# Unrolling TensorE's loop over head pairs, with other orders of weight splits, transposes and exponentials

## What was changed

TensorE's loop over the head pairs is written out as four passes in a row; the other engines keep their loops. TensorE starts the first unit of a pass once the exponentials of the pass before are done, and waits for the copies of the attention output ahead of the second unit. The rows of the eight samples of three groups lie side by side (24 columns), so that q, k and v take one transpose each in one bank, where nine in three banks stood; the scratch tensor in DRAM is laid out by groups. Single parts of the gate's unit stand between the transposes of v. ScalarE takes the first two exponentials ahead of the last two copies and the cast of the second gate unit behind all four, and VectorE splits that unit's weights later. At the end of a pass VectorE splits the next unit's weights ahead of the first sample dots, where it did so between the two.

```diff
 
-GATE_FIRST = 4
 GATE_PARTS = ((2, 2), (2, 1), (2, 1), (1, 1))
-TB_PER_T = 30
+TB_PER_T = 28
 TAP_SLOTS = (3, 3, 3, 4, 4, 4, 5, 5, 3, 3, 3, 3, 3)
 
 
@@ -197,13 +196,14 @@
         mod_mask, at = place("mod_mask", [P, P], F32, at)
 
         at = QR
-        qk, at = place("qk", [P, 6, T], F32, at)
+        TQ = TP + G * TS
+        qk, at = place("qk", [P, 6, TQ], F32, at)
         square, at = place("square", [P, 2, T], F32, at)
         rstd, at = place("rstd", [P, 2, T], F32, at)
-        v_feat, at = place("v_feat", [P, G, T], F32, at)
+        v_feat, at = place("v_feat", [P, G, TQ], F32, at)
         k_tok, at = place("k_tok", [P, NB, G, P], F32, at)
         v_tok, at = place("v_tok", [P, NB, G, P], F32, at)
-        new_tok, at = place("new_tok", [TS, 3, G, P], F32, at)
+        new_tok, at = place("new_tok", [G * TS, 3, P], F32, at)
         probs, at = place("probs", [P, 2, TP], F32, at)
         stat_rows, at = place("stat_rows", [32, P], F32, at)
         assert at <= QR + 4 * (KT * T + 2 * TS * AW)
@@ -298,7 +298,7 @@
             return a.rearrange("p (h c) -> p h c", h=2)
 
         gate_rows = nc.dram_tensor("gate_rows", [P, KT, T], F32).ap()
-        scratch = nc.dram_tensor("new_qkv", [3, TS, G, AW], F32).ap()
+        scratch = nc.dram_tensor("new_qkv", [3, G * TS, AW], F32).ap()
         stat_store = nc.dram_tensor("stat_store", [4 * HEADS, 4, P], F32).ap()
         row_in = mask[0:32, :].rearrange("p (a c) -> p a c", a=4)
 
@@ -549,7 +549,10 @@
                 return 6 + n % 2
 
             def project(i):
-                if i < 2:
+                if i == 0:
+                    if t2 or tt:
+                        pe.wait_ge(exp_done, cnt(16, 0))
+                elif i == 1:
                     pe.wait_ge(o_norm, cnt(2, 2))
                 elif i == 2:
                     pe.wait_ge(gate_copied, cnt(2, 2))
@@ -586,10 +589,10 @@
                     mm = pe.transpose(ps[:, nb, blk * P:(blk + 1) * P], src[:, blk * P:(blk + 1) * P], ident[:, :])
                 mm.then_inc(tb_full, 1)
 
-            def new_transposes(srcs):
+            def new_transposes():
                 nb = bank()
-                for g in range(G):
-                    mm = pe.transpose(ps[0:TS, nb, g * P:(g + 1) * P], srcs[:, g, TP:T], ident[:, :])
+                for n, rows_of in enumerate((qk[:, 0, TP:TQ], qk[:, G, TP:TQ], v_feat[:, 0, TP:TQ])):
+                    mm = pe.transpose(ps[0:G * TS, nb, n * P:(n + 1) * P], rows_of, ident[:, :])
                 mm.then_inc(tb_full, 1)
 
             def score(s):
@@ -646,14 +649,14 @@
             pe.wait_ge(v_done, cnt(3, 2))
             score(0)
             kv_transposes(v_feat[:, 0, :])
+            pe.wait_ge(v_done, cnt(3, 3))
+            gate_parts(1)
             kv_transposes(v_feat[:, 1, :])
-            new_transposes(qk[:, 0:G, :])
-            pe.wait_ge(v_done, cnt(3, 3))
+            gate_parts(1)
             kv_transposes(v_feat[:, 2, :])
-            new_transposes(qk[:, G:2 * G, :])
-            new_transposes(v_feat[:, :, :])
-            gate_parts(GATE_FIRST)
-            pe.wait_ge(tb_free, cnt(TB_PER_T, 19 + 2))
+            new_transposes()
+            gate_parts(2)
+            pe.wait_ge(tb_free, cnt(TB_PER_T, 17 + 2))
             for s in range(NB):
                 turn(s)
                 if s + 1 < NB:
@@ -730,18 +733,21 @@
             pe.wait_ge(head_ones_done, 1)
 
 
-            with pe.Fori(0, 2) as tt:
+            for tt in range(2):
                 for t2 in range(2):
                     qkv_pair(pe, unit, tt, t2)
-            pe.wait_ge(o_norm, 2 + 8)
 
             def tile(n, b, it):
 
                 pe.wait_ge(tile_free, at_(n + 1, b, it))
                 return pair(n % 2)
 
+            pe.wait_ge(exp_done, 4 * 16)
+
 
             for j in range(8):
+                if j == 1:
+                    pe.wait_ge(o_norm, 2 + 8)
                 unit(U_CGATE + j, 0, 0, tile(j, 0, 0), x_high, x_low).then_inc(unit_done, 1)
                 if j == 0:
                     pe.wait_ge(gate_copied, 2 + 8)
@@ -942,18 +948,19 @@
                     act.wait_ge(rows_free, cnt(1, 1))
                     copy_bank(k_tok[:, :, 0, :], P, 512, True).then_inc(tb_free, 1)
                     copy_bank(k_tok[:, :, 1, :], P, 512, True).then_inc(tb_free, 1)
-                next_cast(i)
+                if i < 8:
+                    next_cast(i)
                 done(U_QKV + PER_T * t2 + i, 2 * PER_T, tt)
                 if i < 6:
                     act.activation(halves(square[:, i % 2, :]), pair(i % 3), ACT.Square).then_inc(sq_done, 1)
                 else:
                     if i == 6:
-                        a = act.activation(halves(v_feat[:, 0, :]), pair(0), ACT.Copy)
+                        a = act.activation(halves(v_feat[:, 0, 0:T]), pair(0), ACT.Copy)
                     else:
                         n, vf = 2 * (i % 3), by_residue(v_feat[:, i - 6, 0:TP])
                         act.activation(vf[:, 0:HT // RES, :], ps[:, n, 0:HT].rearrange("p (j r) -> p j r", r=RES), ACT.Copy)
                         act.activation(vf[:, HT // RES:RJ, :], ps[:, n + 1, 0:TP - HT].rearrange("p (j r) -> p j r", r=RES), ACT.Copy)
-                        a = act.activation(v_feat[:, i - 6, TP:T], ps[:, n + 1, TP - HT:HT], ACT.Copy)
+                        a = act.activation(v_feat[:, 0, TP + (i - 6) * TS:TP + (i - 5) * TS], ps[:, n + 1, TP - HT:HT], ACT.Copy)
                     a.then_inc(v_done, 1)
                 if 1 <= i <= 6:
                     if i >= 3:
@@ -962,14 +969,10 @@
             copy_bank(k_tok[:, :, 2, :], P, 512, True).then_inc(tb_free, 1)
             copy_bank(v_tok[:, :, 0, :], P, 512, True).then_inc(tb_free, 1)
             copy_bank(v_tok[:, :, 1, :], P, 512, True).then_inc(tb_free, 1)
-            copy_bank(new_tok[:, 0, :, :], TS, G * P, True).then_inc(tb_free, 1)
-            copy_bank(v_tok[:, :, 2, :], P, 512, True).then_inc(tb_free, 1)
-            copy_bank(new_tok[:, 1, :, :], TS, G * P, True).then_inc(tb_free, 1)
-            copy_bank(new_tok[:, 2, :, :], TS, G * P, True).then_inc(tb_free, 1)
-
-            def exponent(s):
-
-                for n in range(4):
+
+            def exponent(s, parts=range(4)):
+
+                for n in parts:
                     hh, y = n // 2, n % 2
                     c0, c1 = (2 * P, 4 * P) if y else (0 if s else P, 2 * P)
                     col = y * 8 + hh * 4 + s
@@ -983,7 +986,11 @@
                 next_cast(9 + f)
                 act.activation(halves(gate_stage[:, f, :]), pair(2), ACT.Copy).then_inc(gate_copied, 1)
 
-            exponent(0)
+            exponent(0, (0, 1))
+            copy_bank(v_tok[:, :, 2, :], P, 512, True).then_inc(tb_free, 1)
+            copy_bank(new_tok[:, :, :], G * TS, 3 * P, True).then_inc(tb_free, 1)
+            exponent(0, (2, 3))
+            next_cast(8)
             for s in range(NB):
                 c0 = 0 if s else P
                 for hh in range(2):
@@ -1220,7 +1227,7 @@
                 dve.wait_ge(rs_done, cnt(6, i + 1))
                 gain = qk_gain[:, i:i + 1]
                 if i % G == 0:
-                    dve.scalar_tensor_tensor(halves(qk[:, i, :]), pair(i % 3), gain, halves(rstd[:, i % 2, :]),
+                    dve.scalar_tensor_tensor(halves(qk[:, i, 0:T]), pair(i % 3), gain, halves(rstd[:, i % 2, :]),
                                              ALU.mult, ALU.mult).then_inc(norm_done, 1)
                 else:
                     n, to, rs = 2 * (i % 3), by_residue(qk[:, i, 0:TP]), rstd[:, i % 2, :]
@@ -1228,10 +1235,10 @@
                                              rs[:, 0:HT].rearrange("p (j r) -> p j r", r=RES), ALU.mult, ALU.mult)
                     dve.scalar_tensor_tensor(to[:, HT // RES:RJ, :], ps[:, n + 1, 0:TP - HT].rearrange("p (j r) -> p j r", r=RES), gain,
                                              rs[:, HT:TP].rearrange("p (j r) -> p j r", r=RES), ALU.mult, ALU.mult)
-                    dve.scalar_tensor_tensor(qk[:, i, TP:T], ps[:, n + 1, TP - HT:HT], gain, rs[:, TP:T],
+                    dve.scalar_tensor_tensor(qk[:, i - i % G, TP + i % G * TS:TP + (i % G + 1) * TS], ps[:, n + 1, TP - HT:HT], gain, rs[:, TP:T],
                                              ALU.mult, ALU.mult).then_inc(norm_done, 1)
 
-            for i in range(9):
+            for i in range(8):
                 split(U_QKV + PER_T * t2 + i + 2, 2 * PER_T, tt)
                 if i < 6:
                     dve.wait_ge(sq_done, cnt(6, i + 1))
@@ -1241,8 +1248,7 @@
                                       ALU.subtract).then_inc(sq_split, 1)
                 if 1 <= i <= 6:
                     norm(i - 1)
-                if i < 8:
-                    taps(i)
+                taps(i)
 
             def maximum(s):
 
@@ -1257,6 +1263,7 @@
 
             maximum(0)
             taps(8)
+            split(U_QKV + PER_T * t2 + 8 + 2, 2 * PER_T, tt)
             for s in range(NB):
```

(26 more changed lines are left out.)

## The program it belongs to

```python
xn = rmsnorm(x, norm1_g)
q | k | v | glu_a | glu_b | gate_a | gate_c = xn @ w_in      # 1024 -> 3*1536 + 4*1024
q, k = rmsnorm per head of 64 (3 groups x 8 heads)
o_g = dilated window attention, group g = (window 128, 512, 2048; dilation 1, 4, 16)
attn = sum_g softmax_g(lse_g) * o_g                          # 8 heads x 64
c = silu(layernorm(causal depthwise conv, 31 taps, of glu_a * sigmoid(glu_b)))
merged = sigmoid(gate_a) * (attn @ w_attn_out) + sigmoid(gate_c) * (c @ w_conv_out)
h = x + merged @ w_o
y = h + relu(rmsnorm(h) @ w_ff1)**2 @ w_ff2                  # 1024 -> 4096 -> 1024
```

## Baseline

| | |
|---|---|
| Time, median of 3 (lowest to highest) | 1051.63 us (1049.58 to 1053.15) |
| The profiled execution: its own time, its span | 1053.37 us, 1051.6 us |
| TensorE matmuls (PE), busy | 1008.1 us, 96% |
| VectorE (DVE), busy | 602.4 us, 57% |
| ScalarE (ACT), busy | 434.2 us, 41% |
| GpSimd (POOL), busy | 140.9 us, 13% |
| TensorE in the chain that ended last | 88% |

### Profiler output for the unedited kernel

One profiled execution on the slowest core, in us unless ns is written; L12 is line 12 of the kernel. 1 busy time (PEld: TensorE's weight loads), 2 busy tenths in 40 slices (PEclk: granted clock), 3 DMA queues, 4 the chain that ended last, 5 costly groups with the idle time before them and its releaser, 6 DMA issues.

```text
span 1051.6 us, 21887 instructions
## 1 busy us (share of the span) xinstructions
PE 1008.1 (96%) x8334; PEld 978.7 (93%) x8334; DVE 602.4 (57%) x904; ACT 434.2 (41%) x712; POOL 140.9 (13%) x211
## 2 busy tenths in 40 slices
PE   2999999999989999999999999999999999999998
PEld 2899999899879989989988989999999999999998
DVE  3677789688668868967744454554432234443221
ACT  4433334644544463465731443354522124542221
POOL 4000010330240033036210031300000000000010
PEclk9999999999989999999999999999999999999999
DMA  6223586778579478656654222543444434344442
GB/s 184 81 82 98 174 268 214 189 244 293 169 178 347 134 195 280 223 132 172 184 163 172 88 66 80 162 149 125 144 139 131 148 122 150 122 147 132 159 140 70
DMA packets 173667, 169.58 MB, mean 161 GB/s; under 512 B 8506, under 2 KB 163418, under 8 KB 170887
## 3 DMA queue, kind: packets, MB, share of 16 engines
q1 hardware_dynamic: 163271, 138.49, 41.6%
q0 software_dynamic: 10320, 30.09, 10.5%
HBM read 159.19 MB, written 64.86 MB: 213 GB/s over the span
## 4 chain that ended last, share of the span: by engine, by line
PE 88%; ACT 3%; issue 2%; DMA 2%; DVE 2%; SPq 1%; POOL 1%; DVEq 0%; ACTq 0%
PE ps L690 79%; PE ps L630 2%; PE ps L617 1%; DMA w_raw<-in_w_in_dram 1%; DMA chan_rows<-in_norm_g_dram 1%; PE ps L579 1%; PE ps L586 1%; ACT w_high L1012 1%; POOL gate_a L1701 1%; PE ps L807 1%; PE ps L604 1%; PE ps L608 1%; PE ps L796 1%; ACT v_tok L929 0%; DVE conv L1195 0%
## 5 line engine op out<-in xcount | busy, mean ns | idle before, releaser
L1287 DVE TENSOR_TENSOR w_low<-w_raw,w_high 128x1024 fp32r<-128x1024 f32 x152 | 188.6, 1241 | 316.0 <-ACT w_high L1012 315.4
L1012 ACT ACTIVATE w_high<-w_raw 128x1024 fp32r<-128x1024 f32 x152 | 161.0, 1059 | 480.6 <-PE ps L690 461.6
L690 PE MATMUL ps<-x_high,w_high 128*128 128x260 f32 x1600 | 329.7, 287 | 7.7 <-issue 4.0
L690 PE MATMUL ps<-x_high,w_low 128*128 128x260 f32 x1600 | 323.7, 284 | 0.0
L690 PE MATMUL ps<-x_low,w_high 128*128 128x260 f32 x1600 | 323.0, 284 | 0.0
L690 PEld LDWEIGHTS ps<-x_high,w_high 128*128 128x128 f32 x1600 | 248.5, 190 | 13.4 <-issue 9.0
L690 PEld LDWEIGHTS ps<-x_high,w_low 128*128 128x128 f32 x1600 | 248.0, 190 | 0.0
L690 PEld LDWEIGHTS ps<-x_low,w_high 128*128 128x128 f32 x1600 | 247.8, 189 | 0.0
L1195 DVE SCALAR_TENSOR_TENSOR conv<-u_in,chan,conv x240 | 167.9, 746 | 9.4 <-DVE conv L1195 7.9
L690 PE MATMUL ps<-hid_high,w_high 128*128 128x260 f32 x512 | 103.7, 284 | 0.0
L690 PE MATMUL ps<-hid_high,w_low 128*128 128x260 f32 x512 | 103.1, 283 | 0.0
(11 more groups left out here) (245 smaller groups left out, 1048.8 us busy)
## 6 DMA issues: line engine op xcount, KB each, us to landing
w_raw<-in_w_in_dram SPq DMA_DIRECT2D x68, 512.0 KB, 4.4
w_raw<-in_w_ff_dram SPq DMA_DIRECT2D x64, 512.0 KB, 4.0
out_dram<-in_cache_v_dram SPq DMA_DIRECT2D x64, 256.0 KB, 7.9
out_dram<-in_cache_k_dram SPq DMA_DIRECT2D x64, 256.0 KB, 4.0
out_dram<-in_cache_k_dram SPq DMA_DIRECT2D x8, 1022.0 KB, 8.8
out_dram<-in_cache_v_dram SPq DMA_DIRECT2D x8, 1022.0 KB, 9.9
k<-in_cache_k_dram POOLq DMA_DIRECT2D x8, 512.0 KB, 9.0
q<-new_qkv POOLq DMA_DIRECT2D x8, 512.0 KB, 7.7
```

The lines of the kernel that those rows point to most:

```text
L690: mm = pe.matmul(out[:, h, :], w[:, k, n0:n0 + P], x[:, k0 + k, h * HT:(h + 1) * HT], start=(first and k == 0 and n == 0), stop=(last and ...
L1012: act.activation(w_high[a % 2][:, :, :], w_raw[a % 2][:, :, :], ACT.Copy).then_inc(cast_done, 1)
L1287: dve.tensor_tensor(w_low[a % 2][:, :, :], w_raw[a % 2][:, :, :], w_high[a % 2][:, :, :].bitcast(F32), ALU.subtract).then_inc(split_done, 1)
```

## Expected

The prediction took TensorE to bound the stage of the head pairs. Its terms, 5.5 + 3.6 + 8.8 - 2 - 4 - 1.5 = 10.4 us saved, gave 1041 us, between 1035.5 and 1046.

## Measured

Run time went down by 0.66%.

The changed kernel takes 1045.91 us (median of 19 runs, 1042.34 to 1048.57), the kernel before 1052.99 us (19 runs beside it). The ratio is 0.9934, with a 95% interval of 0.9924 to 0.9944: 7 us faster, 5.9 to 8.0.

What follows compares the result with a forecast made beforehand.

Steps and rivals of the forecast that it cites:

- The loop turn: TensorE's turn before the third pass: unrolled, its 4.0 us gap and the slow matmuls behind it should go, saving 5.5 us.
- VectorE's own loop turn: VectorE's turn of its loop over the head pairs, hidden until now, may add 1.5 us.
- The early start: At four pass ends TensorE passes by a wait of about 0.9 us for the attention output's copy, saving 3.6 us.
- The middle of the pass: Gate parts fill gaps of 3.4 and 1.4 us ahead of the transposes, 24 of 36 small transposes go: 8.8 us saved.
- The 2 us set against it: In the middle of a pass, the second half of the first exponentials stands behind two copies: about 2 us lost.
- The late squares: At three pass starts the low half of the squares comes 1 to 2 us late, as VectorE awaits the cast: 4 us lost.

## Afterwards

### Why the change saved 7 us and the sum had 10.4

**Main cause.** TensorE's own gaps in the head pairs went, but VectorE's chain at each pass end could not follow, and TensorE now waits for it. At three pass starts it stands 2.60, 4.50 and 2.58 us for the low half of the squares (9.7 us; none of this in the kernel before), and it soon runs at the 1.2 GHz level (granted clock 0.50 from 402.2 to 405.2 us). With the multiplies and sums of the sample dots all but taken out of VectorE's chain, the first and the last of these waits went, the middle one fell to 1.15 us, the low clock went with them, and the kernel took 1040.5 us against 1045.9.

**The loop turn: gone, and partly taken back.** The prediction gave it 5.5 us. The gap of 4.0 us and the slow matmuls behind it are gone, and written out alone the loop saved 3.9 us (2.5 to 5.4). A wait of 1.16 us for the squares stood in its place, behind VectorE's own loop turn. In the changed kernel it shows as a pause put down to issue between VectorE's last dots and its next split:

```profile
308.68 1.22 DVE L1281 TENSOR_REDUCE s_score<-k 67x1024 f32 x1
311.71 1.23 DVE L1294 TENSOR_TENSOR w_low<-w_raw,w_high 128x1024 fp32r<-128x1024 f32 x1 [1.82 <-issue]
```

It is why the middle one of the three waits is 1.9 us longer than the others. The prediction's 1.5 us for it was near in this kernel.

**The early start: 3.6 us in the sum, nothing measured.** That TensorE no longer waits 0.9 us for the copy of the attention output was counted as a gain at four pass ends. With this part taken back the kernel took 1045.2 us, ratio 0.992 (0.989 to 0.995) against 0.993; a loss of 3.6 us would be 0.997. The waits for the squares shrank by 1.1 us each instead. A wait removed ahead of a longer one on the same path earned nothing.

**The middle of the pass: under-estimated where it stands.** The prediction counted the gaps that gate parts would fill and the small transposes that would go. From the end of the last matmul of the ninth unit to the first transpose of the probabilities the fourth pass took 8.63 us before and 5.99 us after (458.21 less 449.58, and 453.95 less 447.96), 2.6 us. If the other passes do the same, that is 10.6 us in all, where the prediction had 8.8, less 2 us. The 2 us set against it, for exponentials behind two copies, never came: no wait for them is in the trace. But with the middle alone changed the kernel took 1057.5 us against 1053.5, slower: waits of 3.6 us for the second unit's split at two pass ends, with low clock behind, took back what was saved. The trace has no more than that; it is of an execution of 1053.8 us, and the further 4 us of the median are not accounted for.

**The late squares: the step that failed.** The prediction saw the mechanism and the place, waits at three pass starts because VectorE stands for the cast ahead of its dots, but mis-sized the term. It expected the squares 1 to 2 us late and set 4 us for this, with 1.5 us for VectorE's loop turn, and it put the low clock behind the waits at nothing, without a reason, though it had counted slow matmuls behind the gap of the loop turn. Measured in the profiled execution, the term is 16.7 us: 9.7 us of waits and 7 us of slower work behind them. The first unit behind the waits took 7.18, 7.17 and 8.03 us (granted clock 0.78, 0.78 and 0.69) where a unit takes 5.75, and the four matmuls of the sums, from the start of the first to the end of the last, 0.82, 1.23 and 1.23 us where they add 0.48 in an unbroken row: 5.1 and 1.8 us. Not all of the 1.8 us is low clock: in the kernel without the dots they take 0.76 us behind a wait at the full clock.

The waits were longer than forecast because the squares came later. Before the change the squares of the fourth pass were ready 1.1 us ahead of their need (404.55 against 405.6), after it 2.5 us behind (400.88 against 398.35). Of these 3.6 us TensorE's earlier start makes 0.9; the other 2.7 are VectorE's. Most of them are the 3.45 us that it stood for the cast ahead of the dots, where it had stood 1.37 us for the next cast behind them:

```profile
400.98 2.49 DVE L1287 TENSOR_TENSOR w_low<-w_raw,w_high 128x1024 fp32r<-128x1024 f32 x1 [1.37 <-ACT w_high L1012]
```

The dots take 8.5 us of the chain in the changed kernel, the small product among them slowed to 2.58 to 2.89 us from 1.2. That slowing falls together with GpSimd's two sums of channels (at the third pass end from 393.64 to 396.21):

```profile
393.64 2.57 POOL L1642 TENSOR_TENSOR c_sum<-c_sum,conv 128x520 f32<-128x520 f32 x2
```

At each of the three pass ends the product ends 1.1 us after the sums, which is about its own length. In the kernel before the same sums fell on the split shown above, which took 2.49 us and not 1.22, and it too ended 1.1 us after them. So the slowing is in the chain both before and after, and makes only 0.1 to 0.4 us of the difference. The Trainium skill, page "SBUF — State Buffer", section "Who interferes with whom", says that a VectorE instruction with two inputs in SBUF and a GpSimd instruction that reads SBUF contend for ports that they share, as under a lock, and that the order of issue decides which one blocks. The trace agrees in the overlap and in the size (1.4 to 1.7 us more on a product of 1.2 us); no run moved the sums away, so the port itself is argued here, not shown.

**The account.** In the profiled execution the gains on TensorE's side are 10.6 us (middle), 3.7 us (early start) and 5.3 us (the third pass's 91.3 us less the 86.0 that its neighbours take), together 19.6, and the cost is 16.7 us: 3 us net. The span fell by 5.3 us, of which about 1.6 us come from early in the first pass, where the execution before had a granted clock of 0.79 between 138 and 146 us and this one 1.00; 0.8 us are left unaccounted for. The median gain is 7.1 us, so that a typical run of the changed kernel loses about 2 us less than the profiled one, which at 1048.05 us is 2.1 us above its median; which of the slow stretches are shorter in it isn't known.

**Why the new order was needed, and what hid it.** Split and dots in their old order made the changed kernel as slow as the one before, 1053.8 us, with waits of 4.8 us for the split of the second unit. VectorE stood there for the queries, which land 3.9 to 4.6 us after it is ready. The prediction did not look at them. They are late because the cast and split of the second gate unit moved behind the exponentials. In the traces SyncE's next load and its three cache copies then go out on top of the three small stores of the new rows, which took 6.1 us to land instead of 3.0. With that cast and split back in their place, and the dots ahead of the next split again, the stores took 2.5 us and the kernel 1041.5 us, ratio 0.9892 (0.9866 to 0.9917), 4.5 us below the changed kernel. That the burst is what slows the stores is argued from the times at which they go out; no run moved it alone. So one part of the change made the data late, and another, which costs 2.5 us alone, was the cover for it. The Trainium skill, page "DMA: Bandwidth & Descriptors", section "Queues, rings and completion order", has each DMA engine take turns between the queues that have work for it, a packet at a time. The stores' time, doubled while another queue is full, agrees; the runs don't show the turns.

**What the dots alone explain.** Without them the gain was 6 us and not the 16.7 that their waits seemed to cost. Once TensorE runs ahead again, it meets four waits of 0.8 to 1.7 us for squares in the passes, three of them behind weight loads that ScalarE stood 7 to 7.8 us for and one behind VectorE's loop turn. Here the price of the waits read from the trace was more than their removal earned. It also bears on the failed step: by removal the late squares cost about 6 us (3 to 9 by the intervals, as it is four runs), which is not far from the 5.5 us set for them, while the gains, summed at 15.9 us, came to 13 us (ratio 0.9878) with the late squares gone. So the sum was also too high because it took every gain at its full length, as if nothing but TensorE's own gaps bound the stage.

### What to carry to other kernels

When gaps of the busiest engine are removed, go along the chain of the engine that feeds it at the same place and count its slack first; the gain ends where that slack ends, and here waits of 2.6 to 4.5 us on TensorE cost more than half as much again in slower matmuls behind them. Moving one split also moves the load and the copies that are released by it: look at what small, urgent transfer goes out at the new time. Try parts alone and in company, as an order that costs 2.5 us in the old kernel was worth 7.5 us in the new one.

### What the runs showed of the hardware

- Waits of 2.58 to 4.80 us on TensorE in the head pairs were each followed by matmuls at the 1.2 GHz level for 2 to 6 us (granted clock 0.61 to 0.82 over the 8 us behind the wait, in all runs); waits of 1.68 us and less were not (1.00). A wait of 1.8 to 1.9 us at the start of the stage was followed by a clock of 0.79 over 8 us in one execution, that of the kernel before, and by 1.00 in the other eight.
- A loop turn cost TensorE 3.8 to 4.6 us where its body held two passes. The trace puts two of the three down to issue, and one to a split of VectorE that had ended 0.7 us before. VectorE paused for 1.8 to 5.9 us at its own turn in the seven traces that put this down to issue; in three of them it was 3.5 us after the cast that it needed had ended. What a turn of VectorE costs by itself is not shown.
- Three stores of 12 KB each took 2.5 to 3.0 us to land (medians) where another queue's load and three cache copies of 254 KB or more had gone out 7 us before (third pass), and 6.1 us, up to 8.3, where these went out in the same 3 us.
